# Hybrid attention, SSD and MoE layer: attention by pairs of heads, another order in the router stretch and the gate unit, smaller pieces at the end

### What is the reference?

```python
h = rms_norm(x, ln1_w);  proj = h @ w_in                    # q, k, v, z, xBC, dt, gate logits
a = causal_attention(rms_norm(q), rms_norm(k), v) @ w_o_attn    # 16 heads of 64
s = mamba2_ssd(z, xBC, dt, ...) @ w_o_ssd                   # 32 heads of 64, chunks of 128
x = x + (sigmoid(g_a) * a + sigmoid(g_s) * s) @ w_out
h2 = rms_norm(x, ln2_w)
top, idx = top_k(h2 @ w_router + b_router, 4);  gates = softmax(top)   # 32 experts
for each expert e and the tokens that chose it:
    gu = h2 @ w_gate_up[e] + b_gate_up[e]                   # 1024 x 2048
    g, u = min(gu[0::2], 7), clip(gu[1::2], -7, 7)
    x += gate * (((u + 1) * g * sigmoid(1.702 * g)) @ w_down[e] + b_down[e])
```

### What does the change do?

Five things are changed. Scores and values are issued for two heads at a time, with their matmuls alternating between the two halves of the rows (scores) or the columns (values) of the array. In the router stretch ScalarE rounds h2 between its other steps and ahead of the router logits' copy, and three small VectorE steps move ahead of the output projection's sum. In an expert, the products of the last two half slabs are issued for unit 0 first and then for unit 1; VectorE finishes unit 0 before it clamps unit 1, and ScalarE copies the turned unit 0 before the sigmoid of unit 1. The last weight piece comes in two DMAs. The final sums and stores go by halves of the columns.

```diff
--- before.py
+++ after.py
@@ -225,6 +225,7 @@
 
         slot_in = [sem(f"slot_in{i}") for i in range(SLOTS)]
         second_in = [sem(f"second_in{i}") for i in range(SLOTS)]
+        last_in = sem("last_in")
         raw_in = [sem(f"raw_in{q}") for q in range(RAW)]
         x_in = [sem(f"x_in{t}") for t in range(NT)]
         x_again = sem("x_again")
@@ -481,7 +482,13 @@
                         sp.dma_start(in_rows[at], expert_slab_source(e, s)).then_inc(slot_in[at], 16)
                     else:
                         sp.dma_start(in_rows[at][:, 0:2 * D], expert_slab_source(e, s)).then_inc(slot_in[at], 16)
-                        sp.dma_start(in_rows[at][:, 2 * D:], expert_slab_source(e, s, 1)).then_inc(second_in[at], 16)
+                        if not extra and e * SLABS + s == EXPERTS * SLABS - 1:
+                            for k in range(2):
+                                sp.dma_start(in_rows[at][:, D * (2 + k):D * (3 + k)],
+                                             w_down[0, e, FF - 2 * P:FF, :].rearrange("(p k) n -> p k n", k=2)[:, k, :]
+                                             ).then_inc((second_in[at], last_in)[k], 16)
+                        else:
+                            sp.dma_start(in_rows[at][:, 2 * D:], expert_slab_source(e, s, 1)).then_inc(second_in[at], 16)
 
             for e in range(EXPERTS):
                 expert(*divmod(e, TURNED), e, False)
@@ -494,9 +501,10 @@
                         at = i * TURNED + (j + 1 - EXPERTS)
                         expert(i, j, sp.value_load(over_i[0:1, bass.ds(at, 1)], min_val=0, max_val=EXPERTS - 1), True)
             for t in range(NT):
-                sp.wait_ge(final, t + 1)
-                sp.dma_start(out_d[:, t, :], resid[:, t, :]).then_inc(out_done, 16)
-            sp.wait_ge(out_done, 16 * NT)
+                for b in range(2):
+                    sp.wait_ge(final, 2 * t + b + 1)
+                    sp.dma_start(out_d[:, t, N * b:N * (b + 1)], resid[:, t, N * b:N * (b + 1)]).then_inc(out_done, 16)
+            sp.wait_ge(out_done, 16 * 2 * NT)
 
 
         @block.gpsimd
@@ -733,16 +741,18 @@
             product(5)
 
 
-            def scores(hd):
-                m, r = divmod(hd, 2)
-                if hd == 0:
+            def scores(m):
+
+                if m == 0:
                     pe.wait_ge(turn_hi, TURNS[("k", 1)] + 2)
                     pe.wait_ge(decay_ready, 1)
-                if hd >= 2:
-                    pe.wait_ge(scores_read, hd - 1)
-                rows = slice(HD * r, HD * (r + 1))
-                pe.matmul(pt[:, hd % 2, 0:P], qT[rows, m, 0:P], kT[rows, m, 0:P], start=True, stop=True)
-                pe.matmul(pt[:, hd % 2, P:3 * P], qT[rows, m, P:T], kT[rows, m, :], start=True, stop=True).then_inc(scores_out, 1)
+                else:
+                    pe.wait_ge(scores_read, 2 * m)
+                halves = [(r, slice(HD * r, HD * (r + 1))) for r in range(2)]
+                for r, rows in halves:
+                    pe.matmul(pt[:, r, 0:P], qT[rows, m, 0:P], kT[rows, m, 0:P], start=True, stop=True)
+                for r, rows in halves:
+                    pe.matmul(pt[:, r, P:3 * P], qT[rows, m, P:T], kT[rows, m, :], start=True, stop=True).then_inc(scores_out, 1)
 
             def turn_probs(hd):
                 pe.wait_ge(probs_ready, hd + 1)
@@ -753,19 +763,21 @@
                     mm = pe.transpose(pa[:, P * q:P * (q + 1)], pr[:, P * (0, 1, 2)[q]:P * (q + 1)], ident[:, :])
                 mm.then_inc(probs_turned, 1)
 
-            def values(hd):
-                m, r = divmod(hd, 2)
-                pe.wait_ge(pt_ready, hd + 1)
-                if hd == 0:
+            def values(m):
+
+                pe.wait_ge(pt_ready, 2 * m + 2)
+                if m == 0:
                     pe.wait_ge(v_ready, 2)
-                if r == 0 and m >= 1:
+                else:
                     pe.wait_ge(o_lo, m)
-                p_t = w(PT + 3 * P * (hd % 2), 3 * P)
-                rows = slice(HD * r, HD * (r + 1))
-                cols = slice(HD * hd, HD * (hd + 1))
-                pe.matmul(pb[rows, 0:P], v_sb[:, 0, cols], p_t[:, 0:P], start=True, stop=True)
-                pe.matmul(pb[rows, P:T], v_sb[:, 0, cols], p_t[:, P:2 * P], start=True, stop=False)
-                pe.matmul(pb[rows, P:T], v_sb[:, 1, cols], p_t[:, 2 * P:3 * P], start=False, stop=True).then_inc(pv_out, 1)
+                heads = [(slice(HD * r, HD * (r + 1)), slice(HD * (2 * m + r), HD * (2 * m + r + 1)), w(PT + 3 * P * r, 3 * P))
+                         for r in range(2)]
+                for rows, cols, p_t in heads:
+                    pe.matmul(pb[rows, 0:P], v_sb[:, 0, cols], p_t[:, 0:P], start=True, stop=True)
+                for rows, cols, p_t in heads:
+                    pe.matmul(pb[rows, P:T], v_sb[:, 0, cols], p_t[:, P:2 * P], start=True, stop=False)
+                for rows, cols, p_t in heads:
+                    pe.matmul(pb[rows, P:T], v_sb[:, 1, cols], p_t[:, 2 * P:3 * P], start=False, stop=True).then_inc(pv_out, 1)
 
             def gate_product(r, q):
 
@@ -775,15 +787,16 @@
                 g = FIRST_SLAB[n] + q // 2
                 slab_product(g, 2 * (n % 2), hT, 4 * (q // 2), q < 2, q >= 2, [q % 2])
 
-            for hd in range(HEADS + 3):
-                if hd < HEADS:
-                    scores(hd)
-                if 2 <= hd < HEADS + 2:
-                    turn_probs(hd - 2)
-                if hd >= 3:
-                    values(hd - 3)
-                if hd < HEADS:
-                    gate_product(*divmod(hd, 4))
+            for m in range(HEADS // 2 + 2):
+                if m < HEADS // 2:
+                    scores(m)
+                if m >= 2:
+                    values(m - 2)
+                for r in range(2):
+                    if m < HEADS // 2:
+                        gate_product(*divmod(2 * m + r, 4))
+                    if 1 <= m <= HEADS // 2:
+                        turn_probs(2 * (m - 1) + r)
 
 
             def xbc_turns(j):
@@ -1003,23 +1016,36 @@
                         pe.wait_ge(bank_read, i * (2 * TURNED) + (2 * j + u - 1))
                     pe.matmul(pt[:, u, :], b_sel[:, :], b_gu[:, N * u:N * (u + 1)], start=True, stop=False, skip_group_check=True)
 
+                def unit(u, s, rows):
+
+                    for b in range(2):
+                        at = D * u + N * b
+                        mm = pe.matmul(pt[ROWS * b:ROWS * (b + 1), u, :], xe[:, s, :], rows[:, at:at + N],
+                                       start=False, stop=s == KD - 1, skip_group_check=True)
+                        if u == 1 and s % 2 == 1:
+                            mm.then_inc(tile_done[b], 1)
+                        elif u == 0 and s == KD - 1:
+                            mm.then_inc(first_unit[b], 1)
+
                 def slab(s):
 
                     rows = landed(s // 2, s % 2)
                     for u in range(2):
-                        for b in range(2):
-                            at = D * u + N * b
-                            mm = pe.matmul(pt[ROWS * b:ROWS * (b + 1), u, :], xe[:, s, :], rows[:, at:at + N],
-                                           start=False, stop=s == KD - 1, skip_group_check=True)
-                            if u == 1 and s % 2 == 1:
-                                mm.then_inc(tile_done[b], 1)
-                            elif u == 0 and s == KD - 1:
-                                mm.then_inc(first_unit[b], 1)
+                        unit(u, s, rows)
+
+                def last_slabs():
+
+                    rows = [landed(UNIT_SLABS - 1, half) for half in range(2)]
+                    for u in range(2):
+                        for half in range(2):
+                            unit(u, KD - 2 + half, rows[half])
 
                 def down_slab(s):
 
                     rows = landed(UNIT_SLABS + s // 2, s % 2)
                     for kk in range(2):
+                        if not shift and TURNED * i + j == EXPERTS - 1 and s == 3 and kk == 1:
+                            pe.wait_ge(last_in, 16)
                         for b in range(2):
                             at = D * kk + N * b
                             mm = pe.matmul(pb[ROWS * b:ROWS * (b + 1), :], actT[:, 2 * s + kk, :], rows[:, at:at + N],
@@ -1069,7 +1095,10 @@
                         turn_gates()
                     if s == (KD - 1 if first else 3):
                         turn_one_hot()
-                    slab(s)
+                    if s < KD - 2:
+                        slab(s)
+                    elif s == KD - 1:
+                        last_slabs()
                     if s == 5 and not first:
                         gather_next(0)
                 if first:
@@ -1367,10 +1396,9 @@
                 act.wait_ge(turn_out, TURNS["h2"] + r + 1)
                 act.activation(oT[0][:, 4 * q:4 * q + 4, P * t:P * (t + 1)], h2_bank[r].rearrange("p (a b) -> p a b", a=4),
```

(24 more changed lines are left out.)

### What does the profiler show before the change?

How to read it: one execution, slowest core, us unless ns; L and a number is a source line. 1 busy time by engine, 2 the same in 40 slices (tenths; PEclk the granted TensorE clock), 3 DMA queues, 4 the chain that set the end, 5 groups by cost and what they waited for, 6 DMA issues and landing times.

```text
span 1389.2 us, 15978 instructions
## 1 busy us (share of the span) xinstructions
PE 1275.0 (92%) x6697; PEld 661.4 (48%) x6697; DVE 455.8 (33%) x832; ACT 350.7 (25%) x588; POOL 48.4 (3%) x74
## 2 busy tenths in 40 slices
PE   5999999999998999999988888988888988889996
PEld 4877799888877333333333333333333333333332
DVE  4757757677766212111211112111112111112111
ACT  4655476546543111111110111110111110111110
POOL 3000000022120000000000000000000000000000
PEclk9999999999999999999999999999999999999999
DMA  8454345443389799999999999999999999999995
GB/s 258 146 181 133 103 160 182 154 150 130 119 285 380 281 428 425 425 422 425 429 423 427 425 423 426 426 427 425 424 425 426 426 425 426 424 424 426 426 426 246
DMA packets 69022, 470.28 MB, mean 339 GB/s; under 512 B 5524, under 2 KB 5600, under 8 KB 36176
## 3 DMA queue, kind: packets, MB, share of 16 engines
q1 hardware_dynamic: 67152, 464.02, 82.0%
q0 software_dynamic: 1792, 5.18, 1.4%
HBM read 468.12 MB, written 1.05 MB: 338 GB/s over the span
## 4 chain that ended last, share of the span: by engine, by line
PE 51%; DMA 41%; DVE 5%; ACT 1%; issue 1%; DVEq 0%; SPq 0%; ACTq 0%
PE pu L614 16%; PE pt L1012 12%; DMA raw<-in_w_gate_up 10%; DMA freed<-in_w_gate_up 10%; DMA gates_rows<-in_w_gate_up 10%; DMA work<-in_w_gate_up 10%; PE pb L1025 8%; PE pu L652 5%; PE pa L1033 1%; PE pu L982 1%; PE pt L830 1%; PE pa L842 1%; DVE w_lo L1456 1%; PE pt L678 1%; PE pb L943 1%
## 5 line engine op out<-in xcount | busy, mean ns | idle before, releaser
L1012 PE MATMUL pt<-freed,xeT 128*64 128x512 f32 x768 | 176.0, 598 | 22.1 <-DMA freed<-in_w_gate_up 21.3
L614 PE MATMUL pu<-w_hi,part_a 128*128 128x512 f32 x512 | 168.2, 401 | 7.3 <-DVE w_lo L1456 5.4
L1456 DVE TENSOR_TENSOR w_lo<-raw,w_hi 128x2048 fp32r<-128x2048 f32 x56 | 128.7, 2317 | 48.3 <-ACT w_hi L1133 48.3
L1012 PE MATMUL pt<-raw,xeT 128*64 128x512 f32 x512 | 118.2, 599 | 15.3 <-DMA raw<-in_w_gate_up 14.8
L1856 DVE TENSOR_SCALAR gm<-pt 128x256 f32<-128x256 f32 x64 | 27.2, 424 | 290.4 <-PE pt L1012 287.4
L1874 DVE SCALAR_TENSOR_TENSOR d_parts<-pb,g_row,d_parts 128x512 fp32r<-128x512 f32 x32 | 24.0, 751 | 269.7 <-ACT d_parts L1411 269.7
L614 PEld LDWEIGHTS pu<-w_hi,part_a 128*128 128x128 f32 x512 | 97.1, 190 | 31.2 <-issue 9.2
L1133 ACT ACTIVATE w_hi<-raw 128x2048 fp32r<-128x2048 f32 x56 | 105.6, 1906 | 23.3 <-PE pu L614 20.8
L1012 PEld LDWEIGHTS pt<-freed,xeT 128*64 128x64 f32 x768 | 50.7, 136 | 127.2 <-issue 82.6
L614 PE MATMUL pu<-w_lo,part_a 128*128 128x512 f32 x256 | 100.5, 393 | 0.0
L1025 PE MATMUL pb<-freed,actT 128*64 128x512 f32 x384 | 89.5, 600 | 0.1
(11 more groups left out here) (296 smaller groups left out, 1573.5 us busy)
## 6 DMA issues: line engine op xcount, KB each, us to landing
freed<-in_w_gate_up SPq DMA_DIRECT2D x48, 2048.0 KB, 34.7
raw<-in_w_gate_up SPq DMA_DIRECT2D x32, 2048.0 KB, 34.3
freed<-in_w_down SPq DMA_DIRECT2D x48, 1024.0 KB, 33.1
raw<-in_w_in SPq DMA_DIRECT2D x40, 1024.0 KB, 5.2
beyond_rows<-in_w_gate_up SPq DMA_DIRECT2D x16, 2048.0 KB, 33.6
gates_rows<-in_w_gate_up SPq DMA_DIRECT2D x16, 2048.0 KB, 34.9
work<-in_w_gate_up SPq DMA_DIRECT2D x16, 2048.0 KB, 35.0
raw<-in_w_down SPq DMA_DIRECT2D x32, 1024.0 KB, 33.4
```

What stands on the lines that cost most here:

```text
L614: last_mm = pe.matmul(dst, stat_parts[a], move_parts[b], start=first and q == 0, stop=last and q == 2)
L1012: mm = pe.matmul(pt[ROWS * b:ROWS * (b + 1), u, :], xe[:, s, :], rows[:, at:at + N], start=False, stop=s == KD - 1, skip_group_check=True)
L1456: dve.tensor_tensor(w_lo[:, g % RING, :, :], raw[:, g % RAW, :, :], w_hi[:, g % RING, :, :], ALU.subtract).then_inc(lo_ready, 1)
```

### How fast was the old version?

| | us |
|---|---|
| median of 3 runs (1390.74 to 1392.5) | 1392.41 |
| profiled execution, its own time | 1390.98 |
| its span | 1389.2 |
| TensorE busy | 1275.0 (92%) |
| VectorE busy, ScalarE busy | 455.8 (33%), 350.7 (25%) |
| DMA, mean rate over the span | 339 GB/s |
| attention: two successive gate products of 2.96 us start at | 129.51, 134.60 |
| VectorE and ScalarE busy from 120 to 140 | 13.86, 9.26 |
| last expert: last gate products start; first half of the activation transposed; down product starts | 1366.81; 1372.20; 1373.23 |
| final: sums start on VectorE; stores issued | 1383.48; 1384.73 |

### What was predicted before the run?

The prediction took the full DMA weight stream from 500 us, released by TensorE, to bound the kernel. Attention 8.6, router 3.2, gate unit 1.0 and final sums and stores 0.4 made 13.2 us off 1392.4: 1379.2 us, range 1376.5 to 1384.0.

### Faster or slower?

The edit saved 1.2% of the run time.

| | before | after |
|---|---|---|
| median of 4 runs, us | 1391.95 (1390.74 to 1392.5) | 1375.85 (1374.14 to 1377.9) |
| profiled execution, us | 1390.98 | 1376.94 |
| its span, us | 1389.2 | 1374.9 |

The ratio of after to before is 0.9884, 95% interval 0.9872 to 0.9897: 16.1 us or 1.2% faster. The forecast was 1379.2 us with a range down to 1376.5, so the time lies 0.65 us outside it, on the fast side.

The account below looks back on a forecast made before the run.

Parts of the forecast that it names:

- What paced the kernel: From 500 us the weights' stream is full at 425 GB/s, so time saved ahead of it arrives at the end one for one.
- the attention term: Attention on TensorE: 1.15 us saved for each of 8 pairs of heads, less 0.6 us, so 8.6 us.
- the ends of the stretch: Attention: 0.6 us taken off the pairs' saving for a longer drain and small waits.
- a pair of values: Attention: values of two heads interleaved take 1.04 us together, not 1.60, saving 0.56 us.
- The scores, forecast at 1.1: Attention: scores of two heads on the two row halves take about 1.1 us, not 1.70.
- The router term: Router stretch: selection 2.8 us earlier, and TensorE's 3.00 us wait nearly gone for another 0.4, together 3.2 us.
- The gate unit: Experts: first half turned about 0.5 us earlier, once in the first expert and once in the tail, 1.0 us.
- The final pieces: End of the kernel: final sums and stores in halves save 0.4 us.
- the last weights come in two pieces: Last expert: splitting the last slab saves nothing, as it landed long before.
- The forecast's strongest case against: Attention: late probabilities stall TensorE over 1.6 us each pair, time stays at 1392 us; chance of same 0.03.

### Why was the prediction wrong, and what the time is made of?

**The main cause** of the 16.1 us is attention by pairs of heads. Alone in the kernel before, it took 1379.51 us against 1391.92, 12.4 us less, and its stretch of the trace went from 81.57 to 68.72 us. With the whole change, the stretch took 69.31. Two heads cost TensorE 10.18 us before (twice 5.09) and cost 8.19 after, 1.99 less. For eight pairs that would be 15.9 us. The first pair, which has no transposes or values behind its scores yet, gained 1.07 (95.30 to 102.90 before, 96.08 to 102.61 after). The last gained nothing: from its scores to the first xBC product it took 13.95 us before (162.92 to 176.87), 14.77 after (150.62 to 165.39) and 14.14 with attention alone changed (150.23 to 164.37), as its transposes and values have no gate product beside them, and TensorE waits.

**What paced the kernel was read rightly.** The forecast said that from 500 us on the weights' stream is full, so that what is saved ahead of it arrives at the end in full. From the first expert's down product to the last addition to the tokens the kernel before took 905.56 us and the changed one 905.37, though it began at 477.06 in the one and at 461.96 in the other; five of the variants took 905.2 to 906.5, and one, partly at half clock, 907.4.

**The step that failed is the size of the attention term, 8.6 us for 12.3 to 12.9.** The forecast charged a pair with 1.15 us less than two heads where 1.99 were measured, and took off 0.6 us in all for the ends of the stretch where 3.1 to 3.7 were missing. The two errors are of opposite sign, some 6.7 us too little for eight pairs and 2.5 to 3.1 too little for the ends, so it is partly luck that the term was off by no more than 3.7 to 4.3. For a pair, two things were missed.

- The forecast priced a pair of values by the last two heads of the trace before, 1.04 us, which had interleaved. But they had been issued one behind the other, and the second began 0.25 us behind the first (175.83, 176.07). With their matmuls alternating the values take 0.81; with each head's together in the changed kernel they took 1.08, the second 0.28 behind the first. That is 0.23 of the miss. The scores, forecast at 1.1, took 1.00 in either order, another 0.10: 0.86 for two heads, where one took 0.85, and 0.14 of waiting.
- It left the transposes and gate products as they were. They got cheaper by 0.50 us for a pair: transposes 0.96 to 0.65, gate products 5.92 to 5.73. Each step had put transposes, which use the whole array, between scores on half its rows and values on half its columns. With single heads, and only the values and transposes swapped so that the transposes stood beside the gate product, the period fell from 5.09 to 4.87 us: 0.22 for one border less. A pair has 3 borders after and had 8 before. If each of the 5 cost the same, which no run shows, an estimate of 1.1 of the 1.99 us is borders, and the rest is two heads side by side on the array's halves.

The Trainium skill, in TensorEngine Tiling (Array Packing), Key Properties, says "Changing tiling mode (not just tile) drains the TensorE", and that different tiles load and multiply in parallel. The traces agree with both: 0.22 us for a border taken away, and 0.81 us for the values of two heads, where one took 0.80.

**The router term was right in kind and too small: 3.2 us for 5.5.** That the split of h2 and the clears stood between the logits and their bias was worth 3.02 us, near the forecast's 2.8. The rest was forecast at 0.4 and measured 2.49: from the bias to the first expert's product 9.71 us before at a granted clock of 0.65, and 7.22 after at 1.00. TensorE had idled 3.00 us ahead of the rank product and came back at half clock (1.2 of 2.4 GHz) for the ranks, the fillers (products whose result nobody reads, there to keep TensorE busy) and the gathers. The idle time itself lay beside VectorE's selection, which took 2.7 us either way; what counted was the clock: from the rank product to the first expert 7.01 us became 4.50, the six filler products alone 2.91 and then 1.65. With the router's order put back in the changed kernel both parts returned, 5.52 us in the trace and 6.1 by the medians. All four traces with that idle time ran the fillers in 2.91 us, the four without it in 1.64 or 1.65. The forecast saw the clock and charged it with too little.

**The gate unit** was forecast at 0.5 us in the first expert and 0.5 in the last. The last gave 0.46 (from its last gate products to its down product 6.42 to 5.96), the first 1.22: there the products of both last half slabs now stand behind the small products that feed VectorE's `g_row`, where one half slab's stood ahead of them, and that hid a wait of 1.17 us for it. With the unit's old order in the changed kernel that wait and 25.18 us for the first expert were back, and 0.47 us in the last. In the 30 experts between, which the weights pace, it is worth nothing, as forecast: from the first down product to the last addition the old order took 907.4 us, 1.7 of it lost to half clock in the last expert, and the new one 905.4.

**The final pieces were forecast at 0.4 us gained and cost about 0.4 by the traces.** Tails took 7.18 to 7.57 us with four stores and 6.58 to 7.09 with two. With only the two stores put back in the changed kernel the tail went from 7.57 to 7.09. The sums take no less for being cut (2.48 us for four, 2.36 for two), and the last of four stores was issued 0.8 us after it, behind another's issue of 1.43 us. A small store landed 0.3 us sooner (3.1 for 3.4), which doesn't pay for that. That the last weights come in two pieces was forecast at nothing. No run takes it alone; the last 16 down products took 3.60 us without a wait before and after.

**What the forecast did not have is the half clock that comes and goes.** The changed kernel's profiled execution lost 1.5 us right behind attention, where the last heads leave TensorE idle, and 1.6 us where the output projection's input is transposed. With attention alone changed, in the same code up to there, neither was seen (234.42 us from attention to the projection, 237.46 in the other), though TensorE had waited as long or longer: 0.94, 0.76 and 1.34 us at the end of attention where the slower execution has 0.93, 0.76 and 0.98, and 1.88 at the projection in both. Of the eight traces three ran partly at half clock behind attention and two at the projection. It hides part of the gain: the mean clocks of the profiled executions lay between 0.994 and 0.998. The Trainium skill, in TensorE: Matmul & The Clock Gate, Part 1, What's actually happening, says of the start of a kernel that how many products run at half clock is "run-variable". The traces show the same in the middle of one, 24.75 and 23.22 us for the same 192 products.

So the medians of the experiments can't be added up. Attention alone gained 12.4 us, and putting back the router's order or the gate unit's cost 6.1 and 2.9, together 21.4 where the whole change gained 16.1. The parts by the traces, where they ran at full clock, come to 12.9 + 5.5 + 1.2 + 0.5 less 0.4 for the tail, 19.7 us as an estimate; some 3.7 of that the profiled execution of the changed kernel lost to half clock.

The forecast's strongest case against was that late probabilities stall each pair by over 1.6 us. It came in small: in the steady part the values start 0.04 us after ScalarE's last copy of probabilities ended (126.56 + 0.47 = 127.03, values at 127.07), some 0.14 us later than where that copy had ended early. A kernel with anything more on ScalarE there would wait more.

What stays open is why two heads' scores, on the halves of the rows, ran side by side from the start in either order of issue, while of two heads' values, on the halves of the columns, the second began 0.28 us behind the first unless their matmuls alternated.

### What carries over to other kernels?

Count the borders between products of different shapes on TensorE (half rows, half columns, whole array) as well as the columns: group what has the same shape, put whole-array transposes beside whole-array products, and put products of both halves next to one another. When a reordering removes an idle time of TensorE ahead of a chain of its products, charge the products behind it with their time at half clock too, all of them. Before you cut the last transfer in pieces, look whether the issue of one more comes after the last result; here it did, and the cut did not pay. And when you pair work on one engine, look at the engine that feeds it: here 0.14 us a pair were already a wait for ScalarE.

### What was not expected of the hardware?

- A border between half-array and full-array products cost 0.22 us on a path that is otherwise full (5.09 to 4.87 us for a head).
- The scores of two heads, on the two row halves, ran side by side (0.86 us for two, 0.85 for one) whether their matmuls alternated or not; the values, on the two column halves, took 0.81 and 1.08 us.
- Half clock that comes or doesn't behind the same waits of 0.8 to 1.9 us: 1.5 us lost on the same 192 products in one execution and none in another.
